# Chunk buffers, split products and the order of the opening in a decoder layer's dilated attention

## The diff under test

The number of slots goes from 4 ring and 10 later ones to 8 and 10; the separate buffers `wl` are gone, and a chunk's low part is written over the chunk in its slot, which is free once its products are done. The queries of steps 2, 3 and 4 are plain float32 products from the slot. The keys of the first strided step come before its query. `weigh_inputs` works on both strided groups at once, 272 columns, 8 units of 4 times 3 split products in place of 16 units of 4 plain ones of 136; the natural inputs and the turned probabilities get high and low parts for it. The local values go to other banks and wait for other signals. The second key chunk comes in two loads; the masks are loaded apart; the last down chunk is multiplied in two halves of columns, and the output is stored from two queues. Not shown are: blocks of tokens dealt to the cores in another order (0, 7, 1, 6, 2, 5, 3, 4), inputs after a core's last token zeroed in its copy, the first chunks laid out by quarters, the value chunks holding both groups for 128 channels, and SiLU written in place.

```diff
         order += [("q", i)]
-    for i in range(LOCALS, STEPS):
+    order += [("k", LOCALS), ("q", LOCALS)]
+    for i in range(LOCALS + 1, STEPS):
         order += [("q", i), ("k", i)]
     order += [("local", p) for p in range(PAIRS)]
...
-SPLIT = [n for n, (what, c) in enumerate(ORDER) if what in ("q", "local", "gate") or what == "k" and c >= LOCALS]
+SPLIT = [n for n, (what, c) in enumerate(ORDER)
+         if what in ("local", "gate") or what == "k" and c >= LOCALS or what == "q" and (c < 2 or c > LOCALS)]
...
-RING, TURNED_SLOTS, NAT_SLOTS, LOCAL_SLOTS = 4, 4, 2, 4
+RING, TURNED_SLOTS, NAT_SLOTS, LOCAL_SLOTS = 8, 4, 2, 4
...
     filled, plan = {}, []
     for n in range(CHUNKS):
-        s, before = free[n]
+        s, before = free.pop(0)
         filled[s] = filled.get(s, 0) + (n > 0)
         plan.append((s, before, filled[s]))
         free.append((s, n))
         if n == AT["k", STEPS - 1]:
             free += [(t, "turned") for t in turned]
         if n == AT["local", PAIRS - 1]:
-            free += [(t, "local") for t in local]
-        if n == AT["v", UNITS // 2 - 1]:
+
+            free += [(t, "weighed" if t == local[2] else "local") for t in (*local[:2], local[3], local[2])]
+        if n == AT["v", KT - 1]:
             free += [(t, "nat") for t in nat]
...
-        ring = sb("ring", [P, RING, CHUNK])
...
+            ring = sb("ring", [P, RING, CHUNK], F32, raw)
+        ring_low = sb("ring_low", [P, RING, CHUNK], F32R)
...
-        wl = [sb(f"wl{b}", [P, CHUNK], F32R) for b in range(SPLITS)]
...
+                sp.dma_start(slot(0)[:, cs], first_in_order[q]).then_inc(first_in[q], 16)
+            n, mid = AT["k", 1], CHUNK // 2
+            sp.dma_start(slot(n)[:, 0:mid], weights[n - 1, :, 0:mid]).then_inc(second_half_in, 16)
+            sp.dma_start(slot(n)[:, mid:], weights[n - 1, :, mid:]).then_inc(chunk_in[PLAN[n][0]], 16)
+            for n in range(AT["k", 1] + 1, AT["k", 2]):
+                load(n)
+            sp.dma_start(coretab[:, 0:T_M1], core_tab[:, 0:T_M1]).then_inc(core_tab_in, 16)
             sp.dma_start(ident[:, :], ident_in).then_inc(ident_in_place, 16)
-            for n in range(3, AT["q", 3]):
+            for n in range(AT["k", 2], AT["q", 2]):
                 load(n)
             for half in range(2):
                 sp.dma_start(xnat[:, 2 * half:2 * half + 2, :], xt_in[:, 2 * half:2 * half + 2, :]).then_inc(xt_loaded[half], 16)
-            for n in range(AT["q", 3], AT["q", LOCALS + 1]):
+                if half == 0:
+                    load(AT["q", 2])
+            for n in range(AT["q", 2] + 1, AT["q", LOCALS + 1]):
                 load(n)
             sp.dma_start(keytab[:, :, :], key_tab).then_inc(key_tab_in, 16)
+            sp.dma_start(coretab[:, T_M1:], core_tab[:, T_M1:]).then_inc(masks_in, 16)
             for n in range(AT["q", LOCALS + 1], AT["q", LOCALS + 2]):
                 load(n)
             sp.dma_start(convp[:, :], conv_in).then_inc(conv_loaded, 16)
 
             sp.wait_ge(xt_low, 4)
             sp.dma_start(xnat[:, :, :], xnat_in).then_inc(xnat_loaded, 16)
-            for n in range(AT["q", LOCALS + 2], AT["out", 0]):
+            for n in range(AT["q", LOCALS + 2], AT["out", PAIRS - 1]):
                 load(n)
 
             sp.wait_ge(p_turned, PAIRS)
...
             def parts_of(n):
-                b = SPLIT_AT[n] % SPLITS
-                return wh[b][:, :], wl[b][:, :]
+                return wh[SPLIT_AT[n] % SPLITS][:, :], slot_low(n)
...
             def queries(i):
                 n = AT["q", i]
-                if i == LOCALS:
-
-                    pe.wait_ge(k_terms, key_parts(LOCAL_KEY_BANKS.index((Q_BANKS[i],))))
-                elif i >= 1:
+                if i >= 1:
                     pe.wait_ge(q_copied, i)
+                o = bank[0:ROWS, Q_BANK, 0:CW]
+                if n not in SPLIT_AT:
+                    arrived(n)
+                    w = cols(slot(n))
+                    for k in range(KT):
+                        last = mm(o, xw[:, k, 0:ROWS], w[:, k, :], start=k == 0, stop=k == KT - 1)
+                    last.then_inc(q_ready, 1)
+                    return
                 high, low = (cols(t) for t in parts_of(n))
-                o = bank[0:ROWS, Q_BANKS[i], 0:CW]
...
+            def weigh_inputs(k):
+
+                if k == 0:
+
+                    pe.wait_ge(k_terms, key_parts(STEPS - 1))
+                    pe.wait_ge(pt_low, 1)
+                if k % (KT // 2) == 0:
+                    pe.wait_ge(nat_low, 2 * (k // (KT // 2) + 1))
+                half, c = divmod(k * P, S)
                 for r in range(RES):
-                    c = (r % 2) * H * J
-                    last = mm(bank[:, b + r // 2, c:c + H * J], xnat[:, r, ks], pt12[:, g, r, :, :], start=True, stop=True)
+                    if k == 0 and r == 2:
+
+                        pe.wait_ge(local_stored, PAIRS)
+                    if k >= 1 and r == 0:
+                        pe.wait_ge(y_stored_act, k)
+                    if k >= 1 and r == 2:
+                        pe.wait_ge(y_stored_dve, k)
+                    o = bank[:, Y_BANK + r, 0:2 * H * J]
+                    high, low = (t[:, r, c:c + P] for t in (nat_high_half(half), nat_half(xnat_low, half)))
+                    by_high, by_low = (t[:, :, r, :, :] for t in (pt12_high, pt12_low))
+                    mm(o, high, by_high, start=True, stop=False)
+                    mm(o, high, by_low, start=False, stop=False)
+                    last = mm(o, low, by_high, start=False, stop=True)
                 last.then_inc(y_ready, 1)
 
-            def own_values(u, hs):
...
             first_keys()
-            local_keys(1)
+            second_keys()
             queries(0)
+            local_keys(2)
+            turn_q(0)
+            queries(1)
+            scores(0)
+            local_keys(3)
+            turn_q(1)
             for i in range(2, LOCALS):
-                local_keys(i)
-                turn_q(i - 2)
-                queries(i - 1)
-                scores(i - 2)
-            queries(LOCALS - 1)
-            turn_q(LOCALS - 2)
+                queries(i)
+                scores(i - 1)
+                turn_q(i)
+            strided_keys(LOCALS, 0)
             queries(LOCALS)
-            scores(LOCALS - 2)
-            turn_q(LOCALS - 1)
             for i in range(LOCALS, STEPS):
                 if i > LOCALS:
                     queries(i)
-                strided_keys(i, 0)
+                    strided_keys(i, 0)
                 turn_q(i)
                 scores(i - 1)
                 if i in MERGE_AT:
                     turn_probs(MERGE_AT[i])
                 strided_keys(i, 1)
             local_values(0)
+            local_values(1)
             scores(STEPS - 1)
-            local_values(1)
             local_values(2)
             turn_probs(PAIRS - 1)
             local_values(3)
+            weigh_inputs(0)
             weigh_local()
-            weigh_inputs(0)
-            weigh_inputs(1)
-            last_u = UNITS // 2 - 1
-            for u in range(last_u):
-                weigh_inputs(2 * u + 2)
-                weigh_inputs(2 * u + 3)
-                arrived(AT["v", u])
-                own_values(u, range(H))
-                halo_values(u)
+            for k in range(KT - 1):
+                weigh_inputs(k + 1)
+                arrived(AT["v", k])
+                own_values(k, range(H))
+                halo_values(k)
 
             def turn_own(half):
...
                 n = AT["down", c]
                 pe.wait_ge(hidden_ready, c + 1)
+                arrived(n)
                 w = rows(slot(n))
                 for f in range(2):
-                    if c == UPS - 1 and f == 0:
-                        pe.wait_ge(last_half_in, 16)
-                    elif f == 0 or c == UPS - 1:
-                        arrived(n)
                     for half in range(2):
                         last = mm(bank[half * OWN:(half + 1) * OWN, F_BANK, :], hid[:, c % 2, f, :], w[:, f, half * S:(half + 1) * S],
-                                  start=c == 0 and f == 0, stop=c == UPS - 1 and f == 1)
-                last.then_inc(down_done if c < UPS - 1 else f_ready, 1)
+                                  start=c == 0 and f == 0, stop=c == UPS - 2 and f == 1)
+                last.then_inc(down_done, 1)
+
+            def down_last():
+
+                c, n = UPS - 1, AT["down", UPS - 1]
+                pe.wait_ge(hidden_ready, c + 1)
+                pe.wait_ge(last_half_in, 16)
+                arrived(n)
+                w = rows(slot(n))
+                for part in range(2):
+                    for f in range(2):
+                        for half in range(2):
+                            at_ = half * S + part * CW
+                            last = mm(bank[half * OWN:(half + 1) * OWN, LAST_BANK + part, 0:CW], hid[:, c % 2, f, :],
+                                      w[:, f, at_:at_ + CW], start=f == 0, stop=f == 1)
```

(140 more changed lines are left out.)

236 lines of the change are left out of this document (130 added, 106 removed).

## The program it belongs to

```python
qkv = (h @ w_in).reshape(B_, S_, N_GROUPS, 3, HEADS_PER_GROUP, HEAD_DIM)
q = rotary(qkv[:, :, :, 0], cos, sin) * (HEAD_DIM ** -0.5)
k = rotary(qkv[:, :, :, 1], cos, sin)
v = qkv[:, :, :, 2]
# for each group: softmax over the window, o and lse; then
w = jax.nn.softmax(jnp.stack(lses, axis=0), axis=0)
o = jnp.sum(w[..., None] * jnp.stack(outs, axis=0), axis=0)
y = o.reshape(B_, S_, ATTN_OUT_WIDTH) @ w_out
x = layer_norm(DEEPNORM_ALPHA * x + y, ln_g[i, 0], ln_b[i, 0])
gate, val = jnp.split(x @ w_up, 2, axis=-1)      # D_FF = 2816
f = (jax.nn.silu(conv3(gate)) * val) @ w_down
x = layer_norm(DEEPNORM_ALPHA * x + f, ln_g[i, 1], ln_b[i, 1])
```

## Baseline

| what | before |
|---|---|
| median of 3 runs | 367.79 us |
| profiled execution | 366.58 us |
| its span on the slowest core | 364.2 us (all cores 358.3 to 364.2) |
| TensorE (PE) busy | 326.6 us, 90% |
| VectorE (DVE) busy | 205.4 us, 56% |
| ScalarE (ACT) busy | 119.8 us, 33% |
| GpSimd (POOL) busy | 84.3 us, 23% |
| moved by DMA | 85.25 MB, mean 234 GB/s |

### Its profile

How to read it: one execution, slowest core, us unless ns; L and a number is a source line. 1 busy time by engine, 2 the same in 40 slices (tenths; PEclk the granted TensorE clock), 3 DMA queues, 4 the chain that set the end, 5 groups by cost and what they waited for, 6 DMA issues and landing times.

```text
span 364.2 us, 6617 instructions; the slowest of 8 cores (358.3 to 364.2 us)
## 1 busy us (share of the span) xinstructions
PE 326.6 (90%) x2793; PEld 275.3 (76%) x2793; DVE 205.4 (56%) x355; ACT 119.8 (33%) x223; POOL 84.3 (23%) x47
## 2 busy tenths in 40 slices
PE   1996949999999999999979999999997999877991
PEld 1995949877888878878869978988667888655650
DVE  0246377897796975997874112221447844354533
ACT  1225452550405504332525122222612722132210
POOL 0010950729726294484030000000010000000001
PEclk9999697999999999999989999999999999999997
DMA  7999678980670606325169999975979999999601
GB/s 167 350 330 325 239 232 266 302 292 13 232 227 5 230 0 232 118 115 173 59 186 304 338 332 345 360 235 213 301 250 281 337 345 337 348 346 344 224 0 29
DMA packets 13004, 85.25 MB, mean 234 GB/s; under 512 B 1584, under 2 KB 2224, under 8 KB 3376
## 3 DMA queue, kind: packets, MB, share of 16 engines
q1 hardware_dynamic: 12976, 84.85, 70.2%
HBM read 84.58 MB, written 0.26 MB: 233 GB/s over the span
## 4 chain that ended last, share of the span: by engine, by line
PE 56%; issue 25%; DVE 10%; DMA 5%; ACT 2%; POOL 0%; POOLq 0%; SPq 0%; DVEq 0%; ACTq 0%
PE bank L500 6%; PE bank L502 6%; PE bank L501 6%; DMA ring<-in_w 5%; PE bank L619 4%; PE bank L630 4%; DVE wl L1009 4%; PE bank L519 2%; PE bank L583 2%; PE bank L484 2%; PE bank L520 2%; PE bank L521 2%; PE bank L638 2%; PE bank L584 2%; PE bank L585 2%
## 5 line engine op out<-in xcount | busy, mean ns | idle before, releaser
L1009 DVE TENSOR_TENSOR wl<-ring,wh 128x1024 fp32r<-128x1024 f32 x38 | 62.1, 1676 | 26.4 <-ACT wh L855 26.2
L855 ACT ACTIVATE wh<-ring 128x1024 fp32r<-128x1024 f32 x52 | 51.8, 1047 | 22.0 <-DMA ring<-in_w 18.2
L500 PE MATMUL bank<-xth,wh 128*128 128x512 f32 x128 | 51.7, 404 | 0.6 <-DVE krot L1037 0.6
L502 PE MATMUL bank<-xth,wl 128*128 128x512 f32 x128 | 50.6, 396 | 0.0
L501 PE MATMUL bank<-xtl,wh 128*128 128x512 f32 x128 | 50.4, 393 | 0.0
L1278 POOL TENSOR_TENSOR wl<-ring,wh 128x1024 fp32r<-128x1024 f32 x14 | 40.9, 2940 | 5.8 <-ACT wh L855 5.8
L1293 POOL TENSOR_TENSOR krot<-krot 128x512 f32<-128x512 f32 x16 | 24.9, 1554 | 49.4 <-DVE krot L1037 49.4
L519 PE MATMUL bank<-wh,xwh 128*68 128x256 f32 x96 | 28.3, 295 | 6.1 <-DVE wl L1009 6.1
L1009 DVE TENSOR_TENSOR wl<-later,wh 128x1024 fp32r<-128x1024 f32 x18 | 21.7, 1219 | 18.8 <-ACT wh L855 18.7
L1149 DVE COPY y<-bank 128x272 f32<-128x272 f32 x16 | 10.5, 658 | 33.0 <-PE bank L619 33.0
L500 PEld LDWEIGHTS bank<-xth,wh 128*128 128x128 f32 x128 | 24.0, 188 | 6.6 <-DVE krot L1037 0.8
(11 more groups left out here) (158 smaller groups left out, 587.4 us busy)
## 6 DMA issues: line engine op xcount, KB each, us to landing
ring<-in_w SPq DMA_DIRECT2D x39, 1024.0 KB, 9.6
later<-in_w SPq DMA_DIRECT2D x32, 1024.0 KB, 16.5
xnat<-in_xt SPq DMA_DIRECT2D x2, 1024.0 KB, 15.9
xnat<-in_xnat SPq DMA_DIRECT2D x1, 2048.0 KB, 14.6
norms<-in_norms SPq DMA_DIRECT2D x1, 1921.0 KB, 13.6
ring<-in_w SPq DMA_DIRECT2D x4, 256.0 KB, 7.0
ring<-in_w SPq DMA_DIRECT2D x2, 512.0 KB, 25.5
xw<-in_xw SPq DMA_DIRECT2D x4, 196.0 KB, 6.2
```

The costliest lines, as they stand in the source:

```text
L500: mm(o, high[:, k, cs], xth[:, k, :], start=k == 0, stop=False)
L502: last = mm(o, low[:, k, cs], xth[:, k, :], start=False, stop=k == KT - 1)
L855: act_(wh[m % SPLITS][:, hs], slot(n)[:, hs], ACT.Copy).then_inc(high_ready, 1)
L1009: tt(wl[m % SPLITS][:, hs], slot(SPLIT[m])[:, hs], wh[m % SPLITS][:, hs].bitcast(F32), ALU.subtract).then_inc(low_dve, 1)
```

## Expected

It took two limits: PE idle at a low clock in the opening, and PE and DMA filled at different times later. Gains of 19, 4, 2, 3 and 1 us sum to minus 29 from 367.8, about 339 us, range 326 to 353.

## On the chip

Change in run time: -8.1%.

The changed kernel took 338.73 us (median of four runs, lowest 336.64). Its ratio to the kernel before is 0.9195, with a 95% interval of 0.9103 to 0.9288. Over the four runs set beside it the kernel before has a median of 384.58 us; that figure holds two slow executions of some 401 us, and the ratio leaves slow executions (the cores of one die at a lower granted clock) out on both sides. The profiled spans are 334.6 us after and 364.2 us before, 29.6 us apart.

The account below looks back on a forecast made before the run.

Parts of the forecast that it names:

- the sum of minus 29: Whole kernel: all gains together take 29 us off 367.8 us, giving about 339 us.
- Opening, forecast minus 19: Start until strided keys begin, read as 78.78 us: their chunk lands near 40, first strided key near 56, minus 19 us.
- the opening was held ahead of the strided keys by a low part: Just ahead of the first strided product: the chain runs over a low part, 3.42 us.
- eight ring slots let loads run on: Up to the strided keys: eight slots let loads run on, part of the minus 19 us.
- plain queries are dearer on PE: Three query chunks without split: 3.9 us of PE per query against 2.8 split, held within the minus 19 us.
- Weighing, forecast minus 4: Weighing of inputs: 16.4 us becomes 96 products of 272 columns at 0.123 us each, 11.8 us; minus 4 us.
- Local values, forecast minus 2: Around the local values: PE idles 2.4 us at clock 0.91, new high and low parts are due there; minus 2 us.
- FFN, forecast minus 3: FFN: four more slots, some 12 us of transfers, return half of PE's 6.4 us idle time; minus 3 us.
- End, forecast minus 1: End of the kernel: halved last product and store; minus 1 us.
- The rival: Later half stays bound by bytes, late loads make the FFN wait away the opening's gain: about 362 us; slower, chance 0.02.

## Looking back

### Why the prediction was right in its sum and wrong in its steps

The change removed waits at both ends of the kernel. In the opening, PE waited for work that ScalarE and VectorE had to do first: giving three query chunks plain products in place of split ones took the kernel before from 367.46 to 361.03 us by itself, and putting the split back into the changed kernel took it from 338.73 to 352.53 us. Part of that last figure is a wait of its own, for a buffer of high parts: with the split put back and the first strided query ahead of its keys again, the kernel took 346.65 us, 7.9 above the changed one. In the later half, the chunk buffers were too few: with four of the eighteen left out, as many as before, the changed kernel took 348.62 us, 9.9 above. These two are the main causes of the drop from 367.8 to 338.7 us. What the slots would give with the slow opening was not measured, so the two figures need not add up. The rest, some 10 us by the starts of the stages (local values, weighing, projection, end), is read from the traces alone; none of those edits was undone by itself, nor was the dealing of tokens to the cores in another order.

Point by point, where the second strided step is the second of the eight steps of the strided groups and starts with its first key product:

- The time, 339 us against 338.73, and the sum of minus 29 against minus 29.6 in the spans, came out well by luck, because misses cancel: two steps were too large by 8 us together (opening, weighing), three too small by 9 (local values, FFN, the stretch ahead of the first gate product).
- Opening, forecast minus 19: measured minus 12.0 on the slowest cores, 10.8 in the median of the cores. This is the step that failed, and it failed in the reading of the trace. I took the product at 78.78 us for the first of the strided keys; the trace has that one at 63.10 us, and 78.78 is where the second strided step begins. My estimate for the other side was too late as well, 56 us for a product that came at 47.7, which took back part of the error; the chunk for it was to land near 40 us and landed at 45.2. Of like with like, second step to second step, the gain is 12.
- That the opening was held ahead of the strided keys by a low part: right for part of the idle time. Of PE's 17.6 us, 7.9 were the wait for the first chunk, 6.1 waits for low parts and 3.6 waits for rotations on VectorE. The whole fell to 7.8 us, and the granted clock rose from 0.91 to 1.00. Of that drop, 3.4 us are a first product at 4.53 us and not at 7.90; they bought nothing, since the first split query starts at 20.43 us where it started at 20.48.
- That eight ring slots let loads run on and so shorten the opening: wrong. With four slots up to the first strided query, the second strided step starts 0.7 us later and the time is 340.68 us. With plain queries the bytes up to the strided keys fill DMA with four slots too; and with split queries and the query first, eight slots keep DMA full from 43 to 53 us (0.52 in the kernel before), but the second strided step starts only 1.7 us earlier than in the kernel before. What shortened the opening were plain queries (5.7 us, and 5.9 in the kernel before by themselves) and, once they are plain, the strided keys ahead of their query (3.4 us).
- That plain queries are dearer on PE, 3.9 us against 2.8: they took 3.5 to 3.6 us, and they paid all the same, because PE gave about 0.8 us and the two other engines were spared a chunk's high and low part (2.00 us on ScalarE and 2.4 to 3.4 us on VectorE in the traces).
- Weighing, forecast minus 4: measured minus 2.8. The spacing of 0.123 us was right (0.125), but each unit starts and ends with a step of 0.21 to 0.23 us.
- Local values, forecast minus 2, since new high and low parts were due there: measured minus 5.1 in the two stretches from the second strided step to the weighing. The wait of 2.4 us for VectorE's last rotation fell away, as the local values now go to a bank that does not wait for it, the clock did not drop, and the new work found idle time on both engines: PE idles nowhere from 160 to 200 us.
- FFN, forecast minus 3, half of the idle time: measured minus 7.2, all of it. This is a term that was mis-sized. Four more slots carry some 12 us of transfers (an estimate from 4 MB at the 342 GB/s of the windows), more than the 6.7 us that PE idled, so nothing was left to halve. They are filled before the FFN: from 160 to 200 us the DMA share is 0.75, and with the four slots left out it is 0.43. After the change PE is busy in the FFN for 69.65 of 70 us and the DMA share is 0.80 where it was 0.85.
- Between the projection and the first gate product, 1.5 us that the forecast left out: the small products for the LayerNorm of the halo (the four rows ahead of a core's tokens) now run within the value product, and PE's wait of 1.58 us for these rows is gone.
- End, forecast minus 1: measured minus 1.0.
- The rival, in which the gain of the opening is waited away in the FFN (362 us), named a real mechanism: with fourteen slots in the later half, and the same fast opening, PE idles 8.4 us in the FFN. The kernel is 10 us slower by it, not 23, and the eighteen slots prevent it.

### What to carry to other kernels

A product that is cheaper on TensorE may cost more in the kernel: count what its preparation takes on the engines behind it, and in which order their lists run. When a change shortens an early stage, ask whether the late stage's transfers were ahead only thanks to the slow start. More slots pay for a stage that lacks bytes if DMA has idle time ahead of it to fill them; they pay nothing where DMA has been full from the start. And before pricing a stage, find its first instruction in the timeline by its line and its count, not by the row in a chain: the same line appears in every step.

### What the runs showed of the hardware

TensorE's granted clock was low in the kernel before behind three of its waits: of 2.97 us up to 36.74, of 5.14 us up to 53.96, and of 2.39 us up to 185.53. Windows of the kernel before (granted clock, DMA share and GB/s are the last three):

```profile
36.00:43.00 7.00, 6.26 (x20) 6.29 (x21) 3.77 (x4) 4.50 (x7) 6.32 (x3) 0.52 0.90 315
43.00:53.00 10.00, 5.81 (x44) 5.48 (x42) 5.23 (x10) 3.33 (x8) 7.21 (x4) 1.00 0.52 150
53.00:60.00 7.00, 6.04 (x31) 6.08 (x32) 4.62 (x6) 4.10 (x5) 0.00 (x0) 0.52 0.74 276
...
184.00:190.00 6.00, 4.47 (x25) 4.47 (x26) 4.89 (x5) 1.24 (x2) 2.35 (x2) 0.72 0.73 232
```

In two stretches of 7 us PE ran near the lower level, 1.2 GHz of 2.4, so products that came behind a wait also took longer. The same 32 products, ahead of the first wait and behind it, and the query behind the second:

```profile
23.44 5.56 PE L484 MATMUL bank<-xw,ring 128*128 128x196 f32 x32
...
36.74 8.46 PE L484 MATMUL bank<-xw,ring 128*128 128x196 f32 x32 [2.97 <-DVE krot L1025]
...
53.96 0.45 PE L519 MATMUL bank<-wh,xwh 128*68 128x256 f32 x1 [5.14 <-DVE wl L1009]
```

The 32 products took 2.9 us more. That query's split products started 0.21 us apart where 0.12 is usual, 5.2 us in all and not 2.8. In the changed kernel the mean clock up to 320 us is 1.00. This gives an estimate for the opening's 12 us, which all lie behind the first split query: 8.5 us less idle time on PE (9.7 to 1.2), some 5.3 us from the clock, and 2.4 us given back by three dearer queries; 0.6 us is left over.

VectorE was held up beside GpSimd. The small addition into `qpad` took 1.77 us while GpSimd made low parts of the inputs, and 0.41 us where GpSimd was idle (two rows of VectorE's timeline of the changed kernel):

```profile
44.35 1.77 DVE L1176 TENSOR_TENSOR qpad<-qt 128x136 f32<-128x136 f32 x1
...
62.85 0.41 DVE L1176 TENSOR_TENSOR qpad<-qt 128x136 f32<-128x136 f32 x1
```

and GpSimd's row beside the first:

```profile
36.34 9.51 POOL L1423 TENSOR_TENSOR xtl<-xnat,xth 128x1024 fp32r<-128x1024 f32 x4
```

The four operations of GpSimd end at 45.85 us and the slow addition at 46.12. The Trainium skill, "SBUF — State Buffer", section "SBUF: two separate sides", calls the port pair that the two engines share an exclusive lock: the one that starts first holds it for the whole instruction, also where VectorE's operation has two inputs in SBUF and GpSimd's reads SBUF. The trace agrees: both operations are of that kind, and the slow addition ends 0.27 us after GpSimd's last.
